# Hybrid attention block: x and x1 in one ring of four tiles, stores on the sync queue, weight sums and differences on VectorE

**Trace summary.** How to read it: one execution, slowest core, us unless ns; L and a number is a source line. 1 busy time by engine, 2 the same in 40 slices (tenths; PEclk the granted TensorE clock), 3 DMA queues, 4 the chain that set the end, 5 groups by cost and what they waited for, 6 DMA issues and landing times.

```text
span 1533.7 us, 19644 instructions
## 1 busy us (share of the span) xinstructions
PE 1429.6 (93%) x7206; PEld 1196.2 (78%) x7206; DVE 1093.5 (71%) x1507; ACT 637.0 (42%) x1112; POOL 633.0 (41%) x541
## 2 busy tenths in 40 slices
PE   2897999999999999999999879999999989999992
PEld 2886777887888888888887767888888778888882
DVE  6759845678788888865414797777766788686857
ACT  2533524455666566652214552222224234242430
POOL 3315422233232232212214435766553844546457
PEclk9999999799999999999999989999999999999996
DMA  9388854122121111155542324444447453444332
GB/s 353 68 256 261 241 131 144 42 76 68 43 65 54 36 51 45 40 176 165 164 138 96 124 69 153 163 151 151 152 151 272 153 219 140 162 145 158 110 138 109
DMA packets 129702, 208.31 MB, mean 136 GB/s; under 512 B 19525, under 2 KB 84549, under 8 KB 126023
## 3 DMA queue, kind: packets, MB, share of 16 engines
q1 hardware_dynamic: 124874, 192.41, 38.4%
q0 software_dynamic: 4736, 14.68, 2.7%
HBM read 146.24 MB, written 54.53 MB: 131 GB/s over the span
## 4 chain that ended last, share of the span: by engine, by line
PE 78%; DVE 7%; POOL 4%; issue 3%; ACT 2%; SPq 2%; DMA 2%; POOLq 0%; DVEq 0%; ACTq 0%
PE ps L2005 17%; PE ps L2007 16%; PE ps L2006 16%; PE ps L2200 4%; PE ps L2011 4%; PE ps L2013 4%; PE ps L2012 4%; PE ps L2216 2%; PE ps L2167 2%; PE ps L2217 2%; PE ps L2168 2%; POOL x_in L1037 1%; DVE acc L1625 1%; SPq L538 1%; POOL hid L943 1%
## 5 line engine op out<-in xcount | busy, mean ns | idle before, releaser
L2005 PE MATMUL ps<-act_hi,a_hi 128*128 128x512 f32 x448 | 192.4, 429 | 1.4 <-DVE a_lo L1481 1.4
L2007 PE MATMUL ps<-act_hi,a_lo 128*128 128x512 f32 x448 | 176.0, 393 | 0.0
L2006 PE MATMUL ps<-act_lo,a_hi 128*128 128x512 f32 x448 | 175.8, 392 | 0.0
L861 POOL TENSOR_SCALAR ssum<-ssum 128x1 f32<-128x1 f32 (+1 forms) x160 | 42.7, 267 | 283.9 <-ACT p_win L1217 140.7
L1811 DVE TENSOR_TENSOR w_lo<-w1s,w_hi 128x1024 fp32r<-128x1024 f32 x54 | 101.5, 1887 | 51.0 <-ACT w_hi L1333 51.0
L920 POOL TENSOR_TENSOR w1s<-w1s 128x1024 f32<-128x1024 f32 x32 | 81.8, 2556 | 120.3 <-DMA w1s<-in_w_fc 72.0
L2005 PE MATMUL ps<-wr_hi,left_hi 128*128 128x512 f32 x320 | 125.4, 392 | 6.3 <-DVE y L1954 6.3
L2006 PE MATMUL ps<-wr_lo,left_hi 128*128 128x512 f32 x320 | 125.1, 391 | 0.0
L2007 PE MATMUL ps<-wr_hi,left_lo 128*128 128x512 f32 x320 | 125.0, 390 | 0.0
L1681 DVE TENSOR_TENSOR pt_lo<-ps,pt_hi 128x512 fp32r<-128x512 f32 (+1 forms) x160 | 103.3, 646 | 19.4 <-ACT pt_hi L1236 18.2
L1409 ACT ACTIVATE left_hi<-left_st 128x2048 fp32r<-128x2048 f32 x28 | 53.7, 1918 | 137.9 <-PE ps L2007 87.1
(11 more groups left out here) (277 smaller groups left out, 4078.7 us busy)
## 6 DMA issues: line engine op xcount, KB each, us to landing
left_st<-h_dram SPq DMA_DIRECT2D x28, 1024.0 KB, 4.9
ada<-in_w_ada SPq DMA_DIRECT2D x48, 512.0 KB, 5.8
h_dram<-hid SPq DMA_DIRECT2D x48, 512.0 KB, 3.1
w1s<-in_w_fc SPq DMA_DIRECT2D x32, 512.0 KB, 4.8
w2s<-in_w_fc SPq DMA_DIRECT2D x16, 1024.0 KB, 7.3
raw<-in_w_in SPq DMA_DIRECT2D x28, 512.0 KB, 4.2
g_dram<-g_out POOLq DMA_DIRECT2D x32, 256.0 KB, 2.4
mg<-g_dram SPq DMA_DIRECT2D x16, 512.0 KB, 3.9
```

Of the source, the lines that this page charges most:

```text
L2005: pe.matmul(dst, wh, mh, start=start, stop=False)
L2006: pe.matmul(dst, wh, ml, start=False, stop=False)
L2007: return pe.matmul(dst, wl, mh, start=False, stop=stop)
```

**Starting point.**

- time, median of three: 1533.8 us
- profiled execution: 1535.47 us, span 1533.7 us
- mean granted clock of TensorE: 0.967 of full
- TensorE busy, whole span: 1429.6 us (93%)
- VectorE / ScalarE / GpSimd busy: 71% / 42% / 41%
- stretch 840 to 850 us: TensorE busy 7.03 us, clock 0.83
- stretch 890 to 900 us: TensorE busy 1.70 us, clock 0.70
- stretch 930 to 940 us: TensorE busy 7.10 us, clock 0.66

**Task.**

```python
y = merged @ w_out
x1 = x + gt1 * rms_norm(y, g_post_mix)
h = rms_norm(x1, g_pre_mlp) * (1.0 + sc2) + sh2
y = square(relu(h @ w_fc1)) @ w_fc2
out = x1 + gt2 * rms_norm(y, g_post_mlp)
```

**Modification.** The four buffers of x and x1 become one ring: x is loaded into a tile of the ring, and x1 is written over it. The sync engine stores x1 and refills a tile once it is stored, squared and scaled. The activation passes over the first two weight blocks move from after tile 5 to tiles 0 and 2, and their residuals to tiles 1 and 3. The four weight sums of the first chunk and the differences T3 and T4 move from GpSimd to VectorE. The last tile's square comes ahead of the weight pass before which it stood behind. The second transposes are spread over both halves of product (1,0), one behind each step.

```diff
--- before.py
+++ after.py
@@ -258,8 +258,7 @@
     b_lo = [place(f"b_lo{i}", kb + 4, [P, 1024], f32r) for i, kb in enumerate(b_at)]
     y = place("y", 128, [P, TT, D_MODEL], f32)
     gt1 = place("gt1", 160, [P, 1024], f32)
-    x_in = place("x_in", 184, [P, 2, 1024], f32)
-    x1 = place("x1", 192, [P, 2, 1024], f32)
+    x1 = place("x1", 184, [P, 4, 1024], f32)
     junk2 = place("junk2", 200, [P, 1024], bf16)
 
 
@@ -649,8 +648,8 @@
             if n == 3:
                 sp.dma_start(gt1[:, :], gt_dram[0:1, :].to_broadcast([P, D_MODEL])).then_inc(gt_in, 16)
                 sp.wait_ge(merge_lo, KT)
-                for t in range(2):
-                    sp.dma_start(x_in[:, t, :], x_v[:, t, :]).then_inc(pair_in[t], 16)
+                for t in range(4):
+                    sp.dma_start(x1[:, t, :], x_v[:, t, :]).then_inc(x_arr[t], 16)
 
 
         def load_w1(j, role):
@@ -708,12 +707,18 @@
 
         for role in range(4):
             load_w1(0, role)
-        for t in range(2, TT):
-            if t == TT - 1:
+        for t in range(TT):
+            if t == TT - 2:
                 load_early_w1(0)
                 load_early_w1(1)
-            sp.wait_ge(x1_made, t - 1)
-            sp.dma_start(x_in[:, t % 2, :], x_v[:, t, :]).then_inc(pair_in[t % 2], 16)
+            sp.wait_ge(x1_made, t + 1)
+            if t >= 2:
+                sp.wait_ge(mix_st[t % 2], 16 * (4 + t // 2))
+            sp.dma_start(x1_v[:, t, :], x1[:, t % 4, :]).then_inc(mix_st[t % 2], 16)
+            if 2 <= t < TT - 2:
+                sp.wait_ge(x1_ms, t - 1)
+                sp.wait_ge(x1n_made, t - 1)
+                sp.dma_start(x1[:, (t + 2) % 4, :], x_v[:, t + 2, :]).then_inc(x_arr[(t + 2) % 4], 16)
         for j in range(FC1_CHUNKS - 1):
             load_w1(j + 1, 0)
             if j:
@@ -756,7 +761,7 @@
         sp.wait_ge(mlp_lo, right_split(ALL_FC2 - 1))
         sp.wait_ge(right_comb, 4 * FC2_CHUNKS)
         for v in range(2):
-            sp.wait_ge(pair_st[v], 16 * (UNITS + TT) // 2)
+            sp.wait_ge(mix_st[v], 16 * (8 + TT) // 2)
         for a in (1, 0):
             for t in range(4):
                 sp.dma_start(x1_in[a][:, t, :], x1_v[:, 4 * a + t, :]).then_inc(pair_in[a], 16)
@@ -964,26 +969,12 @@
                 out, in0, in1 = b, b, e
             pool.tensor_tensor(out[:, :, :], in0[:, :, :], in1[:, :, :], ALU.subtract).then_inc(right_comb, 1)
 
-        w1_combine(0, 0)
-        w1_combine(0, 1)
         for t in range(TT + 1):
             if t < TT:
                 rstd_of(stat[:, t:t + 1], t, y_ms, y_rstd)
             if t:
                 v = t - 1
                 rstd_of(stat[:, 8 + v:9 + v], v, x1_ms, x1_rstd)
-                pool.dma_start(x1_v[:, v, :], x1[:, v % 2, :]).then_inc(pair_st[v % 2], 16)
-        w1_combine(0, 2)
-
-        for k in range(4):
-            pool.wait_ge(t12_made, 2 * k + 1)
-            pool.wait_ge(h2_made, KT + 2 * k + 2)
-            pool.tensor_tensor(h2f[1][:, k, :], h2f[1][:, 4 + k, :], h2f[1][:, k, :], ALU.subtract).then_inc(t34_made, 1)
-        w1_combine(0, 3)
-        for k in range(4):
-            pool.wait_ge(t12_made, 2 * k + 2)
-            pool.wait_ge(h2_lo, 5 + k)
-            pool.tensor_tensor(h2f[0][:, 4 + k, :], h2f[0][:, 4 + k, :], t2f[:, k, :], ALU.subtract).then_inc(t34_made, 1)
         for j in range(1, FC1_CHUNKS):
             for x in range(4):
                 w1_combine(j, x)
@@ -1029,7 +1020,7 @@
 
         def add_x1(a, t):
 
-            pool.wait_ge(pair_in[a], 16 * (TT + 4))
+            pool.wait_ge(pair_in[a], 16 * (TT // 2 + 4))
             for half in range(2):
                 n = 2 * (4 * (1 - a) + t) + half
                 sl = slice(half * CH, (half + 1) * CH)
@@ -1311,7 +1302,7 @@
         def x1_square(t):
             act.wait_ge(x1_made, t + 1)
             act.wait_ge(y_ms, min(t + 2, TT))
-            act.activation(junk2[:, :], x1[:, t % 2, :], ACT.Square, accum_out=stat[:, 8 + t:9 + t]).then_inc(x1_ms, 1)
+            act.activation(junk2[:, :], x1[:, t % 4, :], ACT.Square, accum_out=stat[:, 8 + t:9 + t]).then_inc(x1_ms, 1)
 
         def w1_hi_part(n):
 
@@ -1328,7 +1319,10 @@
             elif n == 1:
                 act.wait_ge(lo_done, R_OUT + KT)
             elif n == 2:
-                act.wait_ge(x1_made, TT - 1)
+                act.wait_ge(x1_ms, TT - 2)
+                act.wait_ge(x1n_made, TT - 2)
+                for v in range(2):
+                    act.wait_ge(mix_st[v], 16 * (4 + 3))
             src = early_w1[i] if j == 1 and i < 2 else w1s[slot]
             act.activation(w1_hi[n % RING][:, :, :], src[:, :, :], ACT.Copy).then_inc(mlp_hi, 1)
 
@@ -1362,13 +1356,13 @@
                 act.activation(junk2[:, :], y[:, t, :], ACT.Square, accum_out=stat[:, t:t + 1]).then_inc(y_ms, 1)
                 if t:
                     x1_square(t - 1)
+                if t in (0, 2):
+                    w1_hi_part(t // 2)
                 if t == 5:
                     h2_evict(0)
-                    w1_hi_part(0)
-                    w1_hi_part(1)
             act.wait_ge(x1_ms, TT - 1)
+            x1_square(TT - 1)
             w1_hi_part(2)
-            x1_square(TT - 1)
             w1_hi_part(3)
 
         for n in range(4, 6):
@@ -1396,7 +1390,7 @@
                 elif n == 0:
                     act.wait_ge(x1n_made, TT)
                     for v in range(2):
-                        act.wait_ge(pair_st[v], 16 * (UNITS + TT) // 2)
+                        act.wait_ge(mix_st[v], 16 * (8 + TT) // 2)
                 act.activation(u_ab[x % 2][:, m, :], ps[:, 4 * (j % 2) + m, :], ACT.Copy).then_inc(u_copy, 1)
 
         def fc2_left_hi(n):
@@ -1797,17 +1791,14 @@
             merge(q)
         merge(KT // 2 - 1, last=True)
         merged_lo(KT // 2 - 1, 1)
-        for n in range(4, 8):
-            out_split(n)
-
-        dve.wait_ge(gt_in, 16)
+        out_split(4)
+        out_split(5)
+
         def w1_lo_part(n):
 
             j, i = SEQUENCE[n]
             src = early_w1[i] if j == 1 and i < 2 else w1s[LEFT_SLOTS[j][LEFT_SOURCE[i]]]
             dve.wait_ge(mlp_hi, n + 1)
-            if n == 2:
-                dve.wait_ge(x1_made, TT)
             dve.tensor_tensor(w1_lo[n % RING][:, :, :], src[:, :, :], full(w1_hi[n % RING][:, :, :]),
                               ALU.subtract).then_inc(mlp_lo, 1)
 
@@ -1822,29 +1813,56 @@
 
         def x1_scale(t):
             dve.wait_ge(x1_rstd, 2 * t + 2)
-            dve.tensor_scalar(y[:, t, :], x1[:, t % 2, :], stat[:, 8 + t:9 + t], None, ALU.mult).then_inc(x1n_made, 1)
-
+            dve.tensor_scalar(y[:, t, :], x1[:, t % 4, :], stat[:, 8 + t:9 + t], None, ALU.mult).then_inc(x1n_made, 1)
+
+        def w1_combine(j, x):
+
+            a, b, c, d, e = (w1s[i] for i in LEFT_SLOTS[j])
+            if x == 0:
+                dve.wait_ge(left_in[LEFT_SLOTS[j][2]], w1_loads(j, 2))
+                dve.wait_ge(left_in[LEFT_SLOTS[j][3]], w1_loads(j, 3))
+                if j:
+                    dve.wait_ge(mlp_lo, w1_split(j - 1, PRODUCTS - 1))
+                out, in0, in1, op = e, c, d, ALU.add
+            elif x == 1:
+                dve.wait_ge(left_in[LEFT_SLOTS[j][0]], w1_loads(j, 0))
+                dve.wait_ge(left_comb, 4 * j + 1)
+                out, in0, in1, op = c, a, c, ALU.subtract
+            elif x == 2:
+                dve.wait_ge(mlp_lo, w1_split(j, 0))
+                dve.wait_ge(left_comb, 4 * j + 2)
+                out, in0, in1, op = a, e, a, ALU.subtract
+            else:
+                dve.wait_ge(left_in[LEFT_SLOTS[j][1]], w1_loads(j, 1))
+                dve.wait_ge(mlp_lo, w1_split(j, 1))
+                dve.wait_ge(left_comb, 4 * j + 3)
+                out, in0, in1, op = b, b, a, ALU.subtract
+            dve.tensor_tensor(out[:, :, :], in0[:, :, :], in1[:, :, :], op).then_inc(left_comb, 1)
+
+        w1_combine(0, 0)
+        w1_combine(0, 1)
+        out_split(6)
+        out_split(7)
+        dve.wait_ge(gt_in, 16)
         for t in range(TT):
             yt = y[:, t, :]
             dve.wait_ge(y_rstd, 2 * t + 2)
             dve.scalar_tensor_tensor(out=yt, in0=yt, scalar=stat[:, t:t + 1], in1=gt1[:, :], op0=ALU.mult,
                                      op1=ALU.mult).then_inc(y_gated, 1)
             dve.wait_ge(y_gated, t + 1)
-            dve.wait_ge(pair_in[t % 2], 16 * (TT // 2 + t // 2 + 1))
-            if t >= 2:
-                dve.wait_ge(pair_st[t % 2], 16 * (UNITS // 2 + t // 2))
-                dve.wait_ge(x1_ms, t - 1)
-                dve.wait_ge(x1n_made, t - 1)
-            dve.tensor_tensor(x1[:, t % 2, :], yt, x_in[:, t % 2, :], ALU.add).then_inc(x1_made, 1)
+            dve.wait_ge(x_arr[t % 4], 32 + 16 * (t // 4 + 1))
+            dve.tensor_tensor(x1[:, t % 4, :], yt, x1[:, t % 4, :], ALU.add).then_inc(x1_made, 1)
             if t:
                 x1_scale(t - 1)
+            if t in (1, 3):
+                w1_lo_part(t // 2)
+            if t in (2, 4):
```

(25 more changed lines are left out.)

**Estimate beforehand.** The chain feeding TensorE's products around the second normalisation was taken as the limit. Earlier transposes, T2 and T4 residual bring the second chunk's first combined product to 922 instead of 932.9 us; about 11 us stay: 1523 us, range 1517.5 to 1529.

**After the run.** Change in run time: -0.28%.

The changed kernel took 1529.26 us (median of 12 runs, 1528.58 to 1531.82) against 1533.72 us of the kernel before beside it (12 runs): ratio 0.9972, 95% interval 0.9962 to 0.9982. So it is 4.5 us faster, not 11.

A forecast was written before the change was run, and what follows sets the result against it.

The forecast's parts named there:

- First half of x1: Transposes of x1's first half, second normalisation: without waits for the store they start about 2.3 us earlier; TensorE waited 3.0 us.
- Second half: Last tile of x1 scaled near 867, not 878.2 us; second transposes met at 870 without waiting, last evicted near 878, not 885.3.
- The start of T2: First combined product starts near 886 rather than 899.3 us, after a wait of some 2 us instead of 8.3.
- Quiet on GpSimd: Without GpSimd's large operations VectorE no longer runs slowly: a 0.75 us scaling had taken 3.52, a 0.68 us difference 1.80.
- From T2's start to the weight residual of the product with T4: VectorE's queue is the limit, 19 us in sum; T4's residual done near 905 rather than 915.7 us.
- The tail: Unchanged 17.2 us from T4's residual to the second chunk's first combined product; last wait grows from 3.8 to about 6 us.
- the forecast of 922 us: Start of the second chunk's first combined product, 922 instead of 932.9 us; about 11 us stay, later work bound by TensorE.

**Why the prediction was right in direction and wrong in size.**

TensorE's products are named by chunk and place; (0,0) is the first of the MLP, T2 the operand of (0,2), the first one made of combined blocks, T3, T1 and T4 those of the next, and (1,2) the first such product of the second chunk. A residual is the part that rounding leaves over, made by VectorE; the second evictions are ScalarE's eight passes that take the transposed second half of x1 out of PSUM. The change was forecast to gain about 11 us and gained 4.5. Positions in the two traces are counted from a common mark ahead of the change, the last eviction of the first half of y, which came 2.3 us later in the trace of the kernel before; the trace of that kernel with a single later instruction moved (the copy, below) has the mark within 0.1 us of the changed kernel's, so the offset is not due to the change.

The main cause, outright: the change gains by ending the waits for the buffers of x1, and most of what was forecast beyond that was held up by one ScalarE instruction pair, the copy of product (0,0) out of PSUM. With that copy moved ahead of the second evictions the changed kernel took 1524.3 us; without, 1529.3 us.

- **First half of x1: right, with the wait a little mis-sized.** x and x1 had two buffers each, and VectorE waited three times, 7.8 us in all, until x1 was stored. The forecast was that the ring of four buffers ends this and takes 2.3 us from a 3.0 us wait of TensorE at the first transposes. It took 1.4 us, and the 16 transposes behind it took 1.94 instead of 3.58 us, because the clock stayed full. TensorE ended the output product 3.0 us earlier, counted from the last eviction of the first half of y. The kernel before with nothing but the ring and the sync engine's stores took 1531.0 us (ratio 0.9980, 0.9966 to 0.9994) and in its trace gained 4.0 us up to the first combined product of the second chunk, against 3.8 us of the whole change.
- **Second half: right in kind, 2.2 us short.** The last scaling of x1 was to end near 867 us rather than 878.2, the second transposes were to find TensorE still at work, and the last was to be evicted 7.3 us earlier. The scaling ended at 865.9 us, by the common mark 10.0 us earlier, the transposes ran without a wait, and the last was evicted 5.1 us earlier. In the kernel before TensorE had three more short waits here that the prediction did not count, of 0.6, 0.6 and 1.0 us; the change ended the first two.
- **The start of T2: wrong, and this is the step that failed.** The prediction put T2 at 886 us, 8 us behind the last eviction, when its operands and its weight residual would be ready, and took the profile's word that the 8.3 us wait was for a residual. The residual was indeed ready at 885.5 us. But T2 adds into the bank of product (0,0), whose copy comes behind two more groups of passes on ScalarE, and T2 started at 892.16 us: 14.2 us after the last eviction, as before. Counted from the common mark that is 8.4 us later than forecast: 2.2 us from the late eviction, 6.2 us from the copy, a condition that the prediction left out.
- **Quiet on GpSimd: right in mechanism, without value at this place.** VectorE's operations were to run faster once GpSimd's large ones beside them were gone. A scaling of 3.52 us took 0.76, a difference of 1.80 us took 0.69. This shortened T2's chain by 2.2 us. But T3, a difference now made on VectorE, started only when T2's residual was done, and held ScalarE's pass over T3, and so the copy, for 2.2 us. With T3 and T4 back on GpSimd the kernel took 1529.0 us, the same time within the noise; that T2 came 14.2 us behind the eviction in these three kernels is a gain and a loss of the same size, by chance.
- **Why nothing pointed to the copy:** in the kernel before the residual ended at 898.84 us and the copy's first half near 899.4. With the copy early in the kernel before, it took 1533.1 us (ratio 0.9997, 0.9981 to 1.0014). With the copy alone out of the way T2 gains 0.6 us against the last eviction, with the slow residual alone (the change) nothing, with both 6.6 us.
- **From T2's start to the weight residual of the product with T4: the limit mis-named.** 19 us were forecast, with VectorE's queue as the limit. It took 17.5 us, 1.3 us more than before, and VectorE was idle for 5.8 us of it, waiting for a weight pass of ScalarE that stood behind copies of TensorE's products. TensorE ran the first product after the long wait at about half speed, 0.43 us a matmul instead of 0.23, with the granted clock at 0.60 from 890 to 900 us. With the copy early VectorE was busy throughout but for 0.2 us, and the forecast fits: 18.3 us.
- **The tail: right, the wait over-sized.** From that residual to the first combined product of the second chunk 17.2 us were forecast, as before; 17.1 us passed, and the wait there grew from 3.8 to 4.5 us, not to about 6. What was won up to there stayed to the end: the spans of the two traces differ by 6.8 us, their starts of this product by 6.1.

With the copy early, product (1,2) starts 114.2 us after the common mark; the forecast of 922 us is 113.0, and the change alone gave 120.1. So the 11 us were about the worth of the change plus one moved line: measured ratio 0.9926 (0.9899 to 0.9952, 4 runs), some 11 us of 1534.2, or 9.8 us by the medians.

The Trainium skill states the two rules behind this. "SBUF — State Buffer", section "SBUF: two separate sides", says that VectorE and GpSimd share a pair of ports which one holds for a whole instruction while the other waits, and that a VectorE operation with two SBUF inputs is among those concerned, against a GpSimd operation that reads SBUF. The traces agree: 0.68 to 0.69 us for the difference with GpSimd idle, 1.80 us beside a GpSimd operation of 1.28 us. "TensorE: Matmul & The Clock Gate", section "Architectural detail: the array is 16× 32×32, not 1× 128×128", says that ScalarE and VectorE take their instructions strictly first in, first out. The traces agree here too: ScalarE began the copy 1.9 us after the start of the last two early weight passes, as they ended, when it was written there, and 27.4 us after their start when it stood behind the passes of T1.

**What to carry to other kernels.**

Before a wait is priced, list every condition that the waiting instruction has in the code, with the time at which each was met; the trace names one, and another may have been met half a microsecond later. In this kernel a product that is added into a bank waits also for the engine that reads that bank first; such a copy can stand in the queue where its source is ready, as here, where the move gave 5 us. Where two gates open together, test each change with the other gate out of the way, or a good part of a change will look worthless.

**What the runs showed that was not expected.**

- The granted clock did not follow the length of a wait alone. Behind a wait of 1.6 or 1.7 us it stayed at 1.00 in the stretch around it. Behind waits of 2.3 and 3.0 us at the first transposes the stretch from 841 to 851 us had 0.83. Behind 3.8 us at product (1,2) the kernel before had 0.66 from 930 to 940 us and ran 0.43 us a matmul instead of 0.23; in the run with the copy early and T3 and T4 on GpSimd the same wait, 3.80 us, left the clock at 1.00 from 920 to 930 us, and the first matmuls ran at full speed.
- GpSimd's short operations suffer too, in both kernels. In the changed kernel the two steps of the reciprocal root for x1 took 1.29 and 1.53 us beside VectorE's work at 838.80 us, against 0.19 and 0.55 us at 821.11 us. The scaling for which the first transposes waited began 0.44 us after VectorE was free, as this root ended. So 0.44 of the 1.6 us of that wait are shown to come from it; why the rest of the forecast 0.7 us was missed stays open.
- Moving the work to VectorE did not raise its busy time (1093.5 us before, 1089.8 after). The four sums and eight differences added 10.0 us, and in the same stretch the last scaling, T2's four differences, the residuals of T2 and T3 and T2's weight residual became 13.5 us shorter.
